# The values of two attentions as one GEMM of 512 columns in place of two halves of 256

**Profiler page.** The page is one execution under the profiler, slowest core; times in us unless marked ns, Lnnn a source line. Parts: engine busy times, 40 slices in busy tenths (PEclk is TensorE's granted clock), DMA queues, the critical chain, the costliest instruction groups (busy, mean ns, idle before and its releaser), DMA issues.

```text
span 2933.5 us, 43958 instructions
## 1 busy us (share of the span) xinstructions
PE 2863.7 (98%) x17663; PEld 2545.0 (87%) x17663; DVE 1894.8 (65%) x3679; ACT 1169.2 (40%) x1988; POOL 169.9 (6%) x204
## 2 busy tenths in 40 slices
PE   7999999999999999999999998999999999999999
PEld 4888888888888888988889878999899999899998
DVE  5789793534567877776656455556666656666765
ACT  4322234334343222332224444444555544454543
POOL 2000020000010000100001110000002001001100
PEclk9999999999999999999999999999999999999999
DMA  8556564312235454454545334656345554435553
GB/s 241 149 174 187 154 216 101 101 55 82 65 114 156 149 169 138 137 164 145 169 137 164 97 89 118 186 165 187 116 132 186 173 184 140 150 109 157 175 187 115
DMA packets 497858, 427.46 MB, mean 146 GB/s; under 512 B 18426, under 2 KB 481706, under 8 KB 497592
## 3 DMA queue, kind: packets, MB, share of 16 engines
q1 hardware_dynamic: 493752, 412.26, 46.2%
q0 software_dynamic: 3904, 12.39, 1.7%
HBM read 423.49 MB, written 6.86 MB: 147 GB/s over the span
## 4 chain that ended last, share of the span: by engine, by line
PE 91%; DVE 5%; ACT 2%; issue 1%; SPq 1%; DMA 0%; DVEq 0%; ACTq 0%
PE gemm L2315 83%; DVE w_low L1569 2%; PE aux L2629 1%; PE aux L2479 1%; ACT w_high L1063 1%; PE aux L2652 1%; PE aux L2517 1%; PE aux L2232 1%; DVE macc L1529 1%; PE gemm L2550 1%; PE aux L2489 1%; ACT pexp L1245 0%; PE aux L2278 0%; PE aux L2259 0%; DMA xrows<-in_ctx 0%
## 5 line engine op out<-in xcount | busy, mean ns | idle before, releaser
L1569 DVE TENSOR_TENSOR w_low<-raw,w_high 128x1024 fp32r<-128x1024 f32 (+2 forms) x720 | 767.1, 1107 | 298.6 <-ACT w_high L1063 297.6
L1063 ACT ACTIVATE w_high<-raw 128x1024 fp32r<-128x1024 f32 (+2 forms) x720 | 647.4, 947 | 527.8 <-PE gemm L2315 370.0
L2315 PE MATMUL gemm<-xh,w_high 128*128 128x512 f32 (+1 forms) x1904 | 682.2, 358 | 4.6 <-issue 2.5
L2315 PE MATMUL gemm<-xh,w_low 128*128 128x512 f32 (+1 forms) x1904 | 675.7, 355 | 0.0
L2315 PE MATMUL gemm<-xl,w_high 128*128 128x512 f32 (+1 forms) x1904 | 675.4, 355 | 0.0
L2315 PEld LDWEIGHTS gemm<-xh,w_high 128*128 128x128 f32 x1904 | 362.5, 190 | 54.5 <-issue 5.7
L2315 PEld LDWEIGHTS gemm<-xh,w_low 128*128 128x128 f32 x1904 | 362.3, 190 | 49.6
L2315 PEld LDWEIGHTS gemm<-xl,w_high 128*128 128x128 f32 x1904 | 362.6, 190 | 48.4 <-issue 0.2
L2315 PE MATMUL gemm<-yh,w_high 128*128 128x256 f32 x1216 | 353.0, 290 | 10.1 <-DVE yl L1632 6.8
L2315 PE MATMUL gemm<-yl,w_high 128*128 128x256 f32 x1216 | 347.4, 286 | 0.0
L2315 PE MATMUL gemm<-yh,w_low 128*128 128x256 f32 x1216 | 347.3, 286 | 0.0
(11 more groups left out here) (354 smaller groups left out, 4087.4 us busy)
## 6 DMA issues: line engine op xcount, KB each, us to landing
raw<-in_ffn_w_in SPq DMA_DIRECT2D x176, 512.0 KB, 5.4
raw<-in_w_mod SPq DMA_DIRECT2D x72, 1024.0 KB, 5.2
raw<-in_w_in SPq DMA_DIRECT2D x50, 1024.0 KB, 5.3
raw<-in_w_up SPq DMA_DIRECT2D x32, 1024.0 KB, 5.5
raw<-in_w_down SPq DMA_DIRECT2D x32, 1024.0 KB, 5.1
raw<-in_ffn_w_out SPq DMA_DIRECT2D x32, 768.0 KB, 4.6
raw<-in_ret_w_in SPq DMA_DIRECT2D x24, 1024.0 KB, 5.1
raw<-in_ffn_w_out SPq DMA_DIRECT2D x32, 640.0 KB, 4.3
```

The source lines that it names most:

```text
L1063: act.activation(wh[i % SPL][:, a:b], raw[slot_of["w", i]][:, a:b], ACT.Copy).then_inc(w_high, 1)
L1569: dve.tensor_tensor(wl[slot][:, a:b], raw[slot][:, a:b], wh[i % SPL][:, a:b].bitcast(F32), ALU.subtract).then_inc(w_low, 1)
L2315: ins = pe.matmul(out, l_, r_, start=first and j == 0, stop=last and j == 2)
```

**Old kernel.**

| what | before |
|---|---|
| time, median of 3 runs | 2934.26 us |
| time of the profiled execution | 2935.29 us |
| its span | 2933.5 us |
| TensorE busy (PE) | 2863.7 us (98%) |
| VectorE busy (DVE) | 1894.8 us (65%) |
| ScalarE busy (ACT) | 1169.2 us (40%) |
| DMA, mean over the span | 146 GB/s |
| granted TensorE clock | 9 tenths or more in all 40 slices |
| share of TensorE in the chain that ended last | 91% |

**Task.**

```python
for l in range(DEPTH):                                   # DEPTH = 2
    h = _rms_norm(x, norm_mix_pre[l])
    proj = jnp.einsum('bsd,de->bse', h, w_in[l])
    dq, dk, dv, mq, mk, mv, c_q, c_kv, k_pe, g = jnp.split(proj, IN_OFFSETS, axis=-1)
    ...
    oa = _diff_attention(dq[..., 0, :], dq[..., 1, :], dk[..., 0, :], dk[..., 1, :], dv, lam, ...)
    ...
    ob = _moba_attention(mq..., mk..., mv..., ...)
    q = jnp.einsum('bsr,re->bse', _rms_norm(c_q, mla_q_norm[l]), mla_w_uq[l])
    ...
    kv = jnp.einsum('bsr,re->bse', _rms_norm(c_kv, mla_kv_norm[l]), mla_w_ukv[l])
```

**Patch.** Each half of a value GEMM was one block of eight rows of 128 channels by 256 columns and gave two chunks of 128 x 256. Now the whole is two blocks of four rows by 512 columns, and gives two chunks of 128 x 512, each of which needs both blocks. `diff_v` stands whole ahead of `mla_uq`. The list of GEMMs beside the differential attention has one GEMM for the values in place of two. `B_wide` was there before, and is used for `ret_v`:

```diff
-            def v_half(name, o, vb, q):
-                add(f"{name}_v{l}{q}", "token_scaled", B_groups(w, WB, 2, c00=o + 1024 + WB * q), Y, L,
-                    dst=lambda i, b=vb: b[:, i % 2, (i // 2) * WB:(i // 2 + 1) * WB], i0=2 * q)
+            def values(name, o, vb):
+                add(f"{name}_v{l}", "token_scaled", B_wide(w, 2, o + 1024), Y, L, dst=lambda i, b=vb: b[:, i, :])
...
-            v_half("diff", 0, v2, 0)
+            values("diff", 0, v2)
             add(f"mla_uq{l}", "scaled", [([(kview(A["mla_w_uq_2"][l], 0, 2, 0, 768), 0, 2, 768)],
...
-            v_half("diff", 0, v2, 1)
...
-            v_half("moba", 1536, v3, 0)
-            v_half("moba", 1536, v3, 1)
+            values("moba", 1536, v3)
...
         def with_diff(l):
-            return [f"moba_k{l}", f"moba_v{l}0", f"moba_v{l}1"]
+            return [f"moba_k{l}", f"moba_v{l}"]
...
-                                act.activation(g.dst(i), ps[:, 0:WB], ACT.Copy, scale=rcol[:, 0:1]).then_inc(free(n), 1)
+                                act.activation(g.dst(i), ps[:, :], ACT.Copy, scale=rcol[:, 0:1]).then_inc(free(n), 1)
...
-                                dve.tensor_scalar(g.dst(i), ps[:, 0:WB], rcol[:, 1:2], None, ALU.mult).then_inc(free(n), 1)
+                                dve.tensor_scalar(g.dst(i), ps[:, :], rcol[:, 1:2], None, ALU.mult).then_inc(free(n), 1)
...
-                run(gemm(f"diff_v{l}0"))
+                run(gemm(f"diff_v{l}"))
                 run(gemm(f"mla_uq{l}", lambda kc: pe.wait_ge(x_low, C["p0"] + kc + 1)))
-                run(gemm(f"diff_v{l}1"))
                 pe.matmul(aux[3][64:96, 0:T], cst[64:96, C_ROT:C_ROT + 32], kpe[64:96, :], start=True,
                           stop=True).then_inc(rot_x, 1)
                 wait_gemm_out(pe, f"mla_uq{l}")
```

More of the change, by code:

```diff
@@ L577, in program @@
                 rb_of[f"gate2{l}{q}"] = (rb, N["rb0"] + 1)
-            for k in range(2):
-                rb_of[f"diff_v{l}{k}"] = rb_of[f"moba_v{l}{k}"] = (rb, N["rb0"] + 1)
+            rb_of[f"diff_v{l}"] = rb_of[f"moba_v{l}"] = (rb, N["rb0"] + 1)
         def square_at(N, x):
@@ L2735, in _ @@
                 pe.wait_ge(t5_in, 128)
-                wait_gemm_out(pe, f"diff_v{l}1")
+                wait_gemm_out(pe, f"diff_v{l}")
                 alongside((f"diff{l}",), attention(f"diff{l}"), both(*(gemm(o, by_chunk=True) for o in with_diff(l))))
@@ L2759, in _ @@
                 ins.then_inc(sub_row, 1)
-                wait_gemm_out(pe, f"moba_v{l}1")
+                wait_gemm_out(pe, f"moba_v{l}")
                 def behind_subln(steps):
```

**Predicted.** TensorE was taken to bound the kernel through its own work and idle gaps. Cheaper products (-2.5), rotation gaps (+2.4) and later attention ends (+8) gave about 8 us over 2934.3: 2942 us, range 2934 to 2950.

**Effect.** The kernel needs nearly the same time, 0.47% more.

The changed kernel took 2949.13 us (median of 6 runs, 2947.14 to 2949.70) against 2934.52 us before (median of 6 runs): a ratio of 1.0047 with a 95% interval of 1.0037 to 1.0058, or 14.6 us slower. The profiled execution took 2949.66 us, with a span of 2947.8 us.

What follows compares the result with a forecast made beforehand.

Steps and rivals of the forecast that it cites:

- the attention would end about 4 us later in each layer: Differential attention beside moba_v: ScalarE and VectorE wait early for TensorE, attention work behind; about 4 us a layer, 8 in all.
- TensorE's work was costed by the distances at full clock: Value GEMMs on TensorE: 512-column products start 0.23 us apart, 256-column ones 0.12 us; 11.0 us against 11.5 per GEMM.
- The gap between mla_uq and the rotations: Without diff_v's second half between them, TensorE waits for the last eviction behind a 2.36 us split; about 1.2 us a layer.
- The cheaper products: Four value GEMMs: 48 products of 512 columns replace 96 of 256 in each, giving back some 2.5 us.

Runs made afterwards that it cites:

- the kernel with only this part of the change: Changed kernel with moba_v again as two halves of 256 columns, diff_v still one GEMM of 512 ahead of mla_uq; 2933.97 us, ratio 0.9999.
- The kernel with all the loss removed: Changed kernel, with ScalarE and VectorE taking their moba_v step two steps later and TensorE given a fourth step; 2932.23 us, ratio 0.9992.

**Why the prediction was right in direction and short in size.**

The main cause of the 14.6 us is the way the wide values of the moba attention fit beside the differential attention. With these values put back into two halves, and all the rest of the change kept, the kernel took 2933.97 us, ratio 0.9999 to the kernel before. With the values left wide, but ScalarE and VectorE taking their step for them two steps later and TensorE stopping a fourth time, it took 2932.23 us. The loss has two parts, both from that place: TensorE waits, and its clock falls because it waited.

The forecast was 2942 us with a range of 2934 to 2950; measured were 2949.13 us. Since the sum had no term for the second part, it was the width of the range that took it in, with 0.9 us to spare, and that is luck. Step by step:

- That the attention would end about 4 us later in each layer, because ScalarE and VectorE take their step for the values before TensorE can serve it, held. It was 4.78 us in layer 0; in layer 1 it was 6.02 us, which fell to 4.49 (41.87 against 37.38) once the low clock was taken away, so the order cost about 9.3 us in both, in place of 8. ScalarE stood 2.52 us before the release of the first block, VectorE 3.75 us before the second chunk, each with attention work next in its program. Letting both take this step two steps later gave back 3.15 us of layer 0's 4.78, and a fourth step of TensorE on top gave back the rest.
- The step that failed is that TensorE's work was costed by the distances at full clock, 0.12 us for 256 columns, everywhere. The sum had no term for the clock. In the changed kernel TensorE's granted clock was 0.50 (1.2 GHz) behind the attention, products started 0.21 us apart, and two chunks of gate0 took 9.05 us in place of 6.29 in layer 0 and 7.85 in place of 6.30 in layer 1. The rest of the clock's share lies in layer 1: 1.53 us inside its attention, and 1.5 us in its first GEMM (14.99 us against 13.50, from the small products ahead of it to those behind it). About 1.9 us come back later (from the small products behind gate0's two chunks to the first reciprocal of the last norm 339.2 us against 341.1). With the gaps filled by products that do nothing, the attention ended as late as before filling, the clock behind it stayed at 1.00, and the kernel was 7.3 us above the kernel before. So the waiting is half of the loss or somewhat more (9.3 us by the lateness of the attentions, 7.3 us by this kernel's time), and the clock is the rest. On such gaps the Trainium skill ("TensorE: Matmul & The Clock Gate", section "A second HAM failure mode: psum-queue depth-cycling") says that short idleness between groups of matmuls, if it comes often enough, makes the clock go up and down and lowers the throughput. The trace agrees: no single gap here was longer than 1.45 us, and the clock fell.
- The gap between mla_uq and the rotations was forecast at 1.2 us a layer and was 0.54 us. The split of 2.36 us did stand ahead of the last two evictions, but in layer 0 it began at 2050.78 us, while TensorE had products of mla_uq until about 2052.8 us, so most of it ran beside them. Together with the cheaper products of diff_v the gap came to nothing: from the layer's first small products to the first scores layer 0 took 63.62 us against 63.49, and the kernel with only this part of the change took the time of the one before.
- The cheaper products were put at 2.5 us. The forecast's own figures, 48 times 0.23 us against 96 times 0.12 us in four GEMMs, give 1.9 us. In the changed kernel, over 22 distances from 2096.30 to 2101.32 us, products of 512 columns start 0.228 us apart, which makes it 2.3 us. The kernel with all the loss removed came out 2.6 us less than the one before, at a ratio of 0.9992 with an interval of 0.9983 to 1.0001, but its profile has only 0.6 us of that in the attentions, and 2.0 us in the stretch behind gate0 of layer 1, where nothing was changed (339.1 us against 341.1). So the lower price of a product is shown, and a gain of the kernel is not. The Trainium skill ("TensorE: Matmul & The Clock Gate", section "Wait — 56ns, not 53.3ns?") gives a fixed cost of about 2.5 ns for each matmul on top of its columns at full clock. The trace agrees with the kind of cost and shows more of it in these fp32r products: twice 0.12 us less 0.228 us leaves some 12 ns.

The errors, then, in the profiled spans: the missing clock about 5.4 us (2.76 + 1.53 + 1.55 + 1.5 - 1.9), the attention 1.3 us more than thought, and 1.2 us of saving counted twice, since the 9.3 us of the attention already have the cheaper products of moba_v in them; against these 1.3 us too much for the rotations. That is 6.6 of the 6.7 us by which the forecast of 7.9 fell short. The fit is closer than single profiled executions can carry, and the 1.9 us are no doing of the waits: the kernel with the moba values in halves (339.0 us) and the one with all the loss removed (339.1 us) are as short there, and it is the kernel before that has a granted clock of 0.56 from 2672 to 2678 us.

What stays open is why low stretches away from the attention lie where they do. In the changed kernel one stands in the first GEMM of layer 1, where the change altered no instruction and the waits ahead of it are the same (0.62 and 1.20 us in both kernels).

**What to carry to other kernels.**

Where several engines interleave two streams by counting steps, a GEMM with fewer and larger chunks is a new schedule and not only a new shape: look for what each engine's step waits for, and put it where the other engine has already gone by. A few short gaps of TensorE can cost half as much again in the clock, or more, on top of the waiting, so a forecast of new gaps in a dense stretch needs a second term, read as the count of products in equal stretches and not as busy time. A saving of half a microsecond for each GEMM is worth a change only if it leaves the fit of the streams alone.

**What the hardware showed that was not expected.**

- The granted clock fell to 0.50 with TensorE busy for 4.77 of 7.50 us before it and with no single gap over 1.45 us; with 5.70 of 7.00 us busy in the same place, partly by useless products, it stayed at 1.00. The stretches are those of layer 0.
- 27 added products in each layer made the kernel about 7 us faster than the same kernel without them.
- The same gaps do not always have the same clock behind them. At the end of the MLA attention TensorE waits 1.6 and 1.0 us in both layers of every kernel. In the kernel before, the clock then was 1.00 in layer 0 and 0.56 in layer 1; in the kernel with the filled gaps it was 0.72 in layer 0 and 1.00 in layer 1.
- The first GEMM of layer 1 ran its first products at a clock of 0.64 in the changed kernel (22 products in 4.00 us) and at 1.00 in the kernel before (32 products), with the same instructions and the same waits right ahead of it. The kernel with ScalarE and VectorE two steps later had a low clock there too (0.52), the one with filled gaps had not. A change in one place can thus go together with another clock hundreds of microseconds later; how, no run shows.
